# The gate projection of the retention by seven products on token halves, with its sums on VectorE

### What does this kernel compute?

```python
def _layer(...):
    ...
    u_lat = _modulate(h_lat, sh_m, sc_m)                     # 256 tokens x 1024
    q, k, v, g, glu, gates = _split_proj(u_lat @ p['w_in'] + p['b_in'])   # g: 2048 columns
    ...
    o, _, _ = _retention_bidir(q, k, v, lg_f, lg_b, s_f, s_b)
    mix = _merge_branches(o, g, glu, gates, p)
    ...                                                      # then the experts, then a second block

def _merge_branches(o_ret, g, glu, gates, p):
    ret = jax.nn.silu(g.astype(jnp.float32)) * _head_norm(o_ret).reshape(b_, l_, RET_V)
    y_a = ret @ p['w_ret_out']
    za, zb = jnp.split(glu, 2, axis=-1)
    z = za * jax.nn.sigmoid(zb)
    z = _depthwise_conv(z, p['conv_dw'], p['conv_dw_b'])     # 31 taps
    z = jax.nn.silu(_layernorm(z, p['conv_ln_g'], p['conv_ln_b']))
    y_b = z @ p['w_conv_out'] + p['b_conv_out']
    ga, gb = jnp.split(jax.nn.sigmoid(gates.astype(jnp.float32)), 2, axis=-1)
    return (ga * y_a + gb * y_b) @ p['w_mix_out'] + p['b_mix_out']
```

### What was edited?

`g` becomes four further problems of seven products. A problem is 256 tokens x 1024 x 512 columns; its halves are 128 tokens, 512 of depth and 256 columns, so that one product is four matmuls of 256 columns. Five sums of the tokens' halves (`tok_sums`, 128x512 each) are made once, in heads 1 to 5; five sums of each weight block (128x1024 each) by `add_weights`, those of the first block behind the last head, the others in between the products of the block before. `normalise` is cut into four parts. The taps change their places: none behind the last product of the values (4 before), in a head ahead of `stats` and none in the last one, and none in the blocks of `g`. Most of `late_modulation` moves behind the taps, as `late_folds`.

```diff
-        SEVEN = [("k", b) for b in range(2)] + [("v", b) for b in range(4)]
+        SEVEN = [("k", b) for b in range(2)] + [("v", b) for b in range(4)] + [("g", b) for b in range(4)]
+        G7 = 6
+        gate_raw = [small[:, i, :].rearrange("p (a n) -> p a n", a=LT) for i in range(2)]
+        halves = [[uT[:, 4 * k:4 * k + 4, P * t:P * (t + 1)] for k in range(2)] for t in range(LT)]
+        tok_sums = [extra[:, 512 * q:512 * (q + 1)].rearrange("p (a n) -> p a n", a=4) for q in range(5)]
...
+            def gate_products(b):
+                i = G7 + b
+                B11, _, _, B22 = quarters(i)
+                made = 5 * G7 + 10 + 5 * b
+                for p, (x, y, sums) in enumerate(((tok_sums[0], B11, 5 * G7 + 6), (tok_sums[1], B22, 5 * G7 + 7),
+                                                  (halves[0][0], sum_at(i, 0), made + 1), (halves[1][1], sum_at(i, 1), made + 2),
+                                                  (tok_sums[2], sum_at(i, 2), made + 3), (tok_sums[3], sum_at(i, 3), made + 4),
+                                                  (tok_sums[4], sum_at(i, 4), made + 5))):
+                    n = 7 * i + p
+                    if p == 0:
+                        w_wait(pe, seven_job(i)["w"])
+                    pe.wait_ge(sums_made, sums)
+                    if n >= 7 * G7 + 4:
+                        pe.wait_ge(seven_kept, n - 3)
...
+                    for k in range(4):
+                        ins = pe.matmul(gate_bank(7 * b + p), x[:, k, :], y[:, k, :], start=k == 0, stop=k == 3)
+                    ins.then_inc(job_done if p == 6 else seventh, 1)
...
             for b in range(4):
-                job(J["g", b, 0])
+                gate_products(b)
                 if b:
                     turn_ret(b - 1)
+            pe.wait_ge(seven_kept, 7 * len(SEVEN) - 2)
             job(J["gates", 0, 0])
             turn_ret(3)
+            pe.wait_ge(seven_kept, 7 * len(SEVEN))
...
-                        taps((1, 1, 2, 2, 2, 4)[i])
+                        taps((1, 1, 2, 2, 2, 4)[i] if (i, p) != (5, 6) else 0)
...
             for h in range(HEADS):
...
+                taps(4 if h < 7 else 0)
                 if h:
                     stats(h - 1)
                 if h + 2 < HEADS:
                     context_decay(h + 2)
-                taps(4)
+                if 1 <= h <= 5:
+                    x, y, op = TOK[h - 1]
+                    V_.tensor_tensor(tok_sums[h - 1], x, y, op).then_inc(sums_made, 1)
             job_wait(dve, J["ada", 11, 0])
...
+            for q in range(3):
+                add_weights(G7, q)
+            late_modulation()
+            for q in range(3, 5):
+                add_weights(G7, q)
             stats(HEADS - 1)
-            late_modulation()
...
-            for b in range(4):
-                with_bias(J["g", b, 0], 4 + b, raw2)
-                dve.wait_ge(g_silu, b + 1)
-                o = On[:, :, b * 512:(b + 1) * 512]
-                say(dve, V_.tensor_tensor(o, o, raw2, ALU.mult), ret_ready, b + 1)
-                taps(20)
+            def add_gate_product(b, p):
+                n = 7 * (G7 + b) + p
+                seven_wait(dve, G7 + b, p)
+                M, out = gate_bank(7 * b + p), gate_raw[b % 2]
...
+                if p < 2:
+                    dve.wait_ge(bias_full[b % 2], 16 * ((4 + b) // 2 + 1))
+                    plus, minus = ((two[0], bias[0]), (two[1], bias[1])) if p == 0 else ((one[1], bias[1]), (one[0], bias[0]))
+                    V_.tensor_tensor(plus[0], M, plus[1], ALU.add)
+                    ins = V_.scalar_tensor_tensor(minus[0], M, -1.0, minus[1], ALU.mult, ALU.add)
+                else:
+                    for out in ((one[1], two[1]), (two[0], one[0]), (one[0], two[1]), (two[1],), (one[0],))[p - 2]:
+                        ins = V_.tensor_tensor(out, out, M, ALU.add)
+                say(dve, ins, seven_kept, n + 1)
+            for b in range(4):
+                for p in range(7):
+                    add_gate_product(b, p)
+                    if p == 1 and b:
+                        gate_ret(b - 1)
+                    if p > 1 and b < 3:
+                        add_weights(G7 + b + 1, p - 2)
+                    if p == 3:
+                        normalise(b)
+            gate_ret(3)
             taps(DT * TAPS - tap_at[0])
+            late_folds()
```

More of the change, by code:

```diff
@@ L105, in make_jobs @@
     order = (("mix1", (("ada", 4, ["ada"]), ("piece", PIECES, []), ("glu", 4, ["cm8"]), ("q", 2, ["cm8"]),
[1 row of a table removed]
+                       ("k", 2, ["seven"]), ("v", 4, ["seven"]), ("ada", 8, ["ada"]), ("g", 4, ["seven"]), ("gates", 4, ["cm8"]),
                        ("ret", 4, ["cm16"]), ("cout", 2, ["cm8"]), ("mix", 2, ["cm8"]))),
@@ L116, in make_jobs @@
                     jobs.append(dict(src=src, b=b, kind=kind, half=half, w=len(loads), i=len(jobs), pair=dense % 2, use=dense // 2))
-                    dense += (src != "ada" or b == 11) and (src, b) != ("glu", 2) and src not in ("k", "v")
+                    dense += (src != "ada" or b == 11) and (src, b) != ("glu", 2) and src not in ("k", "v", "g")
                     if src == "glu" and b < 3:
@@ L364, in glu_at @@
             return MB[2 + c // 2][:, c % 2, :] if b == 2 else PP[J["glu", b, 0]["pair"]][:, c, :]
-        SEVEN = [("k", b) for b in range(2)] + [("v", b) for b in range(4)]
+        SEVEN = [("k", b) for b in range(2)] + [("v", b) for b in range(4)] + [("g", b) for b in range(4)]
[3 more added lines that the diff above has]
+        tok_sums = [extra[:, 512 * q:512 * (q + 1)].rearrange("p (a n) -> p a n", a=4) for q in range(5)]
+        of_half = lambda t, half: flat(t)[:, half * 2048:half * 2048 + 1024].rearrange("p (a n) -> p a n", a=4)
+        of_rest = lambda t, half: flat(t)[:, half * 2048 + 1024:(half + 1) * 2048].rearrange("p (a n) -> p a n", a=4)
+        g_sums = [[kw, of_half(V, 0), of_half(V, 1), Kc[:, 0:4, :], Kc[:, 4:8, :]],
+                  [of_rest(V, 0), of_rest(V, 1), KQ[:, 0:4, :], KQ[:, 4:8, :], KQ[:, 8:12, :]]]
         def seven_job(i):
@@ L384, in sum_at, with gate_bank @@
         def sum_at(i, q):
+            if i >= G7:
+                return g_sums[(i - G7) % 2][q]
             return w_sums[q] if i >= 2 else k_sums[(5 * i + q) % 8]
+        def gate_bank(n):
+            x = J["gates", 0, 0]["pair"]
+            return PP[x if n % 4 < 2 else 1 - x][:, 2 * (n % 2), :]
         lat1, lat2, ctx1, ctx2 = uT[:, 0:4, :], uT[:, 4:8, :], ucT[:, 0:4, :], ucT[:, 4:8, :]
@@ L516, in _ @@
             for n in range(8):
[L518 to L521, removed]
+                if n >= 2:
                     pool.wait_ge(seven_kept, 7 * (n + 1))
@@ L651, in _ @@
             for b in range(4):
-                j = J["g", b, 0]
-                act.wait_ge(pair_free[j["pair"]], j["use"] + 1)
-                nc.scalar.activation(raw[:, :, :], raw[:, :, :], ACT.Silu).then_inc(g_silu, 1)
+                act.wait_ge(seven_kept, 7 * (G7 + b + 1))
+                nc.scalar.activation(gate_raw[b % 2], gate_raw[b % 2], ACT.Silu).then_inc(g_silu, 1)
                 if b:
@@ L977, in seven_products @@
                     ins.then_inc(job_done if p == 6 else seventh, 1)
-            for i in range(len(SEVEN)):
+            for i in range(G7):
                 seven_products(i)
+            def gate_products(b):
[12 more added lines that the diff above has]
+                        pe.wait_ge(seven_kept, n - 3)
+                    elif n % 2 == 0:
+                        j = J["gates", p // 2, 0]
+                        pe.wait_ge(pair_free[j["pair"]], j["use"])
+                    for k in range(4):
+                        ins = pe.matmul(gate_bank(7 * b + p), x[:, k, :], y[:, k, :], start=k == 0, stop=k == 3)
+                    ins.then_inc(job_done if p == 6 else seventh, 1)
             def scores(h):
@@ L1378, in late_modulation, with late_folds @@
                                          b_ada[:, 16:48].rearrange("p (b c) -> p c b", c=4), ALU.add))
+            def late_folds():
                 link(V_.tensor_scalar(modT[:, 0, 32:40], modT[:, 0, 32:40], 1.0, None, ALU.add))
@@ L1520, in _ @@
             tap_at = [step]
-            for i in range(len(SEVEN)):
+            for i in range(G7):
                 for p in range(7):
                     add_product(i, p)
-                    if p > 1 and i + 1 < len(SEVEN):
+                    if p > 1 and i + 1 < G7:
                         add_weights(i + 1, p - 2)
@@ L1541, in stats @@
                 say(dve, ins, o_stat, h + 1)
+            (a11, a12), (a21, a22) = halves
+            TOK = ((a21, a22, ALU.add), (a11, a12, ALU.add), (a11, a22, ALU.add), (a21, a11, ALU.subtract), (a12, a22, ALU.subtract))
             for h in range(HEADS):
@@ L1567, in _, with normalise @@
             link(V_.reciprocal(rstd[:, :], rstd[:, :]))
[L1568 to L1572, removed]
-            for b in range(4):
```

(19 more changed lines are left out.)

### Where does the old version spend its time?

The page is one execution under the profiler, slowest core; times in us unless marked ns, Lnnn a source line. Parts: engine busy times, 40 slices in busy tenths (PEclk is TensorE's granted clock), DMA queues, the critical chain, the costliest instruction groups (busy, mean ns, idle before and its releaser), DMA issues.

```text
span 1492.7 us, 19658 instructions
## 1 busy us (share of the span) xinstructions
PE 1442.4 (97%) x8418; PEld 967.7 (65%) x8418; DVE 566.3 (38%) x1159; ACT 224.7 (15%) x430; POOL 17.8 (1%) x38
## 2 busy tenths in 40 slices
PE   8999999999999999999999988898999999999996
PEld 6888888654888886555544444445788886455542
DVE  0467999768802244222222111114223252211122
ACT  0121100421211004111011101012121022111011
POOL 0000000000000010000000000000010000000000
PEclk9999999999999999999999999999999999999999
DMA  9641222855344576999999999997664648999986
GB/s 382 271 158 57 77 107 107 310 217 183 119 163 167 224 313 277 369 426 427 427 427 428 426 426 429 427 416 299 171 220 154 273 169 316 429 427 426 428 339 255
DMA packets 36330, 435.44 MB, mean 292 GB/s; under 512 B 4352, under 2 KB 5768, under 8 KB 10008
## 3 DMA queue, kind: packets, MB, share of 16 engines
q1 hardware_dynamic: 33408, 427.89, 70.4%
q0 software_dynamic: 1664, 4.52, 0.9%
q10 hardware_dynamic: 1176, 1.84, 0.8%
HBM read 431.61 MB, written 2.62 MB: 291 GB/s over the span
## 4 chain that ended last, share of the span: by engine, by line
PE 81%; DMA 13%; DVE 3%; ACT 1%; issue 0%; SPq 0%; POOL 0%; DVEq 0%; POOLq 0%
PE PP L852 20%; PE PP L1163 18%; PE PP L1178 9%; PE MB L976 6%; PE MB L1147 5%; DMA ZC<-in_w_moe 5%; PE PP L863 5%; PE MB L974 3%; PE PP L890 3%; DMA RA<-in_w_moe 2%; DMA Vc<-in_w_moe 2%; DMA ring<-in_w_moe 2%; PE PP L922 2%; PE PP L1139 1%; DMA ring<-in_w_ada 1%; PE MB L922 1%
## 5 line engine op out<-in xcount | busy, mean ns | idle before, releaser
L852 PE MATMUL PP<-uT,ring 128*128 128x256 f32 x704 | 153.2, 379 | 0.0
L852 PEld LDWEIGHTS PP<-uT,ring 128*128 128x128 f32 x704 | 133.4, 190 | 18.5 <-issue 0.5
L1838 DVE TENSOR_SCALAR V<-V 128x1 f32<-128x1 f32 x50 | 7.7, 154 | 307.0 <-PE PP L1163 307.0
L1425 DVE SCALAR_TENSOR_TENSOR ZC<-ZC,vec 128x256 f32<-128x256 f32 x240 | 116.2, 484 | 7.6
L1163 PE MATMUL PP<-ring,const 128*64 128x256 f32 x992 | 112.1, 380 | 5.1 <-DMA ring<-in_w_moe 4.7
L1147 PE MATMUL MB<-V 64*128 64x512 f32 x400 | 112.4, 640 | 1.7 <-DVE V L1861 0.9
L1163 PEld LDWEIGHTS PP<-ring,const 128*64 128x64 f32 x992 | 72.2, 137 | 49.0 <-issue 11.6
L1853 DVE SCALAR_TENSOR_TENSOR V<-V 128x256 f32<-128x256 f32 x100 | 48.5, 485 | 108.7 <-PE MB L1147 94.0
L1178 PE MATMUL PP<-ring,const 128*64 128x512 f32 x336 | 76.7, 599 | 0.0
L716 ACT ACTIVATE V<-PP 128x256 f32<-128x256 f32 x50 | 19.2, 385 | 377.9 <-PE PP L1163 377.9
L863 PE MATMUL PP<-ring,uT 128*128 128x512 f32 x160 | 69.5, 593 | 0.0
(11 more groups left out here) (455 smaller groups left out, 1946.2 us busy)
## 6 DMA issues: line engine op xcount, KB each, us to landing
ring<-in_w_moe SPq DMA_DIRECT2D x54, 2048.0 KB, 18.8
RA<-in_w_moe SPq DMA_DIRECT2D x22, 2048.0 KB, 15.9
ZC<-in_w_moe SPq DMA_DIRECT2D x22, 2048.0 KB, 17.4
KQ<-in_w_moe SPq DMA_DIRECT2D x18, 2048.0 KB, 18.8
Vc<-in_w_moe SPq DMA_DIRECT2D x17, 2048.0 KB, 18.5
extra<-in_w_moe SPq DMA_DIRECT2D x17, 1792.0 KB, 16.3
ring<-in_w_ada SPq DMA_DIRECT2D x12, 2048.0 KB, 8.7
ring<-in_w_gates SPq DMA_DIRECT2D x7, 2048.0 KB, 8.1
```

Of the source, the lines that this page charges most:

```text
L852: ins = pe.matmul(out[:, c, :], W[:, k * width + at:k * width + at + P], X[:, k, :], start=k == 0, stop=k == K - 1)
L1425: ins = V_.scalar_tensor_tensor(conv[:, t, :], zpad[:, t, k:k + L], tap, conv[:, t, :], ALU.mult, ALU.add)
```

### How fast was the old version?

| what | us |
|---|---|
| median of 3 runs (lowest, highest) | 1495.88 (1493.5, 1497.38) |
| the profiled execution, its own time | 1494.77 |
| its span | 1492.7 |
| TensorE busy | 1442.4 (97% of the span) |
| VectorE busy | 566.3 (38%) |
| ScalarE busy | 224.7 (15%) |
| chain that ended last | PE 81%, DMA 13%, DVE 3%, ACT 1% |
| from one head's start on VectorE to the next (299.21 to 307.38) | 8.17 |
| TensorE's own work of one head, where it doesn't wait (308.82 to 316.29) | 7.47 |
| last matmul of the values to the scores of the second head (255.71 to 259.95) | 4.24 |
| `late_modulation`'s first matmuls on TensorE start | 321.79 |

### Faster or slower?

Run time stayed within half a per cent, down by 0.18%.

The changed kernel takes 1492.06 us (median of 16 runs, 1490.2 to 1494.17), the kernel before 1494.55 us in the runs beside it (16 runs, 1492.66 to 1498.21). The ratio is 0.9982 with a 95% interval of 0.9974 to 0.999: about 2.5 us faster, small but clear of the noise. The profiled execution took 1490.59 us, with a span of 1488.6.

What follows compares the result with a forecast made beforehand. The end was set by when TensorE may do the mean, now at 436.37 us; of 11 us saved on TensorE, waiting about 7 for VectorE's sum leaves some 3 to 4.5. Forecast 1492.2 us, range 1487.5 to 1497.5.

Steps and rivals of the forecast that it cites:

- the seven products' saving on TensorE: In the gate projection `g`: 112 matmuls of 256 columns (48.4 us) replace 64 of 512 (55.1 us), 6.7 us less.
- TensorE alone: Up to the mean: without waiting for VectorE, TensorE would reach it some 11 us earlier, near 425 us.
- 27 us of slack: VectorE's idle time ahead of the centring, 27.24 us before the change, predicted to be used up.
- VectorE's sum: Ahead of the mean: VectorE has the convolution's sum ready near 433 us, after blocks, 112 taps and reduction.
- 14 us a block: In the blocks of `g`: VectorE needs about 14 us a block against 13 on TensorE, so no tap fits.
- strongest way to the other side: Blocks of `g` at 16 us on VectorE, half the heads' gain: mean near 444, 1503 us; slower by over 0.3%: 0.10.
- TensorE's wait for this sum: At the mean: TensorE waits about 7 us for VectorE to finish the convolution's sum.
- The shorter heads: In the heads: they end about 5 us earlier, near 317 us, as taps fill VectorE's wait for ScalarE.
- The four taps that leave the way to the second head: Ahead of the second head: four taps are taken off VectorE's way there, 2.1 us.
- TensorE's own time as 7.47: In the heads: once shortened, TensorE's own 7.47 us a head sets their pace.
- 3 to 4.5 us survive: At the mean: of TensorE's 11 us, some 3 to 4.5 remain after its wait and pass to the end.
- The way to the end: Behind the mean: the surviving 3 to 4.5 us reach the end, since the same jobs release the later loads.

### Why was the prediction right?

**The size.** It said 1492.2 us and the kernel took 1492.06, with the kernel before at 1494.55. That the two agree within 0.2 us is partly luck: the forecast was 3.7 us under the three early runs of the kernel before (median 1495.88), and the gain measured against its 16 runs is 2.5 us. The main cause is what the prediction named: VectorE's work, not TensorE's, sets when the mean can start, so that the seven products' saving on TensorE turns into a wait. That wait is 7.83 us in the trace. A kernel that leaves out 16 of the convolution's 248 taps, and so takes work from VectorE alone, had no such wait and took 1481.9 us.

**What each part is worth.** With only the places of the taps in and ahead of the heads changed, and the gate projection left as it was, the kernel took 1489.02 us, 5.9 under before. With the seven products and the old places of the taps it took 1499.28, 4.3 over before. The whole change is the first part less what the second takes back: 1489.02 to 1492.06, 3.0 us. TensorE does save its time on the products (24.28 us for two blocks instead of 27.57). The prediction let TensorE alone come to the mean some 11 us earlier; in the kernel with 16 taps left out, where it doesn't wait, the mean is done 13.1 us earlier. But VectorE gets 20 weight sums of 1.23 us, 48 additions of about 0.42 and five token sums in return, and its 27 us of slack were not enough.

**VectorE's sum.** The prediction had about 14 us a block, the blocks done at 371 and the convolution's sum at 433, counted on from the late modulation at 317.5. In the trace a middle block takes 13.2 us (from 329.75 to 342.95), and not the 16 of the prediction's strongest way to the other side, by which every product would have waited for a semaphore: VectorE's rows of that block show no wait. The last gate ends at 366.5, and the sum is ready at 428.3. Counted from the start of the late modulation's matmuls (predicted near 317, measured 312.56) that is 116 us predicted and 115.7 measured. TensorE's wait for this sum, ahead of the mean, was put at 7 us and is 7.83.

The page "VectorE: DVE Perf Modes" of the Trainium skill, section "The TRN2 errata — SBUF-src ops pay a fixed extra latency per instruction", gives a float32 add of N elements as (N+151)/0.96 ns, checked there at 512 and 2048; an estimate from it is 424 ns for 256 and 1224 for 1024. The trace agrees: 417 to 422 ns for the additions of 256, which read a product from PSUM, and 1223 to 1226 for the weight sums.

**Two terms were mis-sized, and they partly cancel.** The shorter heads were put at 5 us and give 6.5 (66.35 us from the first scores to the late modulation before, 59.84 after). The prediction's own pieces, 0.7 us for each of six heads and 2.1 for four taps, add up to 6.3. Most of it is the pace from head to head. Before, VectorE begins a head every 8.15 us; in the changed kernel TensorE does not wait behind the second head and begins one every 7.23 us. The prediction had TensorE's own time as 7.47, from a stretch that began behind a wait, where the scores take 1.97 us; without the wait they take 1.73. From the second head's scores to the last one's it is 48.87 us before and 43.63 after, 5.2 us less. The four taps that leave the way to the second head were put at 2.1 us and gave 1.0: TensorE's wait there shrank from 2.62 us to 1.58, because VectorE, without these taps, has to wait 1.07 us for the first head's scores. The last 0.2 us lie behind the last head.

These are the rows of the kernel before, VectorE's at the second and third head and TensorE's at the second:

```profile
258.52 0.69 DVE L1548 SCALAR_TENSOR_TENSOR small<-MB,small 128x512 f32<-128x512 f32 x1
...
266.67 0.69 DVE L1548 SCALAR_TENSOR_TENSOR small<-MB,small 128x512 f32<-128x512 f32 x1
```

```profile
259.95 2.05 PE L991 MATMUL MB<-KQ,Kc 128*128 128x256 f32 x4 [2.62 <-DVE small L1550]
```

and of the changed kernel, VectorE's wait first:

```profile
254.76 0.69 DVE L1588 SCALAR_TENSOR_TENSOR small<-MB,small 128x512 f32<-128x512 f32 x1 [1.07 <-PE MB L1024]
```

```profile
256.19 1.10 PE L1024 MATMUL MB<-KQ,Kc 128*128 128x256 f32 x4 [1.58 <-DVE small L1590]
...
263.50 1.03 PE L1024 MATMUL MB<-KQ,Kc 128*128 128x256 f32 x4
...
270.73 1.03 PE L1024 MATMUL MB<-KQ,Kc 128*128 128x256 f32 x4
```

In the kernel before, the clock is at 0.50 behind the wait of 2.62 us, and the second head's scores take 3.42 us instead of 1.97. That costs nothing there: VectorE begins the next head 8.15 us after this one (266.67 after 258.52), the same step as at the heads behind it.

The other term was missing: that the wait at the mean would cost more than its own length. The prediction said that 3 to 4.5 us survive the wait and pass on to the end. The mean does start 5.3 us earlier, counted from the first head, but the clock took back 2.7 us right behind it: 0.76 in the mean (1.19 us instead of 0.43) and 1.96 in the two `ret` jobs (29.59 instead of 27.63). With 36 otherwise useless matmuls in the wait the clock stayed at 1.00, and from the first head to the second mean, which stands behind these two jobs, it was 2.45 us less. So 2.5 us reached the second mean, and 2.5 the end.

The page "TensorE: Matmul & The Clock Gate" of the Trainium skill, section "What's actually happening", says that the throttled state is the default and activity releases it; the trace agrees, with 0.50 behind the wait of 7.83 us and 1.00 where the engine was kept busy.

**The way to the end.** The prediction said that the gain passes on, since the later loads are released by the same jobs. In all five kernels that differ from the kernel before (the whole change, each part alone, TensorE kept busy in the wait, 16 taps left out) the time moved by what the second mean moved, within 0.9 us. The second mean moved by +4.4 to -13.1 us. The DMA share is 1.0 from 640 to 1000 us, and the gain passes through that stretch all the same.

### What carries over to other kernels?

Trading matmuls for additions pays only while the engine that adds has slack up to the point where the two meet: add up its whole work to that point, not block by block, and subtract what its waits give back. When two changes come in one, time each alone: here a new order of a few operations was worth 5.9 us, and the larger rewrite beside it took 3.0 of them back. A wait that is new on TensorE can cost more than its length: here 2.7 us at the lower clock stood behind 7.83 us of waiting. And a slow stretch costs only where its engine sets the pace.

### What did the runs show of the hardware that was not expected?

A wait of 2.62 us ahead of the second head's scores stands in two traces. In the kernel before, the clock is 0.50 in the 2 us behind it; in the kernel with the seven products and the old places of the taps, it is 1.00. First the kernel before:

```profile
259.95:261.95 2.00, 2.00 (x5) 1.64 (x6) 1.27 (x2) 0.66 (x2) 0.00 (x0) 0.50 0.99 408
```

```profile
258.14:260.14 2.00, 2.00 (x12) 1.51 (x16) 1.27 (x2) 0.66 (x2) 0.00 (x0) 1.00 1.05 401
...
436.00:440.00 4.00, 4.00 (x10) 3.19 (x11) 3.38 (x10) 1.44 (x2) 0.00 (x0) 0.50 0.55 233
```

So a wait of the same length does not always bring the clock down. The wait of 4.23 us at the mean did in the second of these kernels (its last row), as did the 7.83 us in the whole change. The start of the program shows it too: TensorE waits 2.29 us there for a block of weights in the kernel with only the taps moved, and the granted clock from 20 to 30 us is 0.83; in the kernel with the seven products and the old places of the taps it waits 2.28 us, and the clock stays at 1.00. The first of these executions came to the first head at 255.32 us, the second at 253.64. These are single profiled executions of each kernel, so a difference of one or two microseconds between two of them can come from this and not from the change.
